# Expert rows of a mixture-of-experts layer: dispatch through a DRAM table in place of selection matrices

## The diff under test

A DRAM table with 320 rows for each of the 8 experts is cleared early in layer 0. After routing, each token row is written to the table twice, at its place in each of its two experts, by six indirect DMAs. For each pair the rows are loaded as plain blocks from the table (for pair i + 1 while pair i is computed), TensorE turns them by transposes, and the result rows are stored back to the table. After the last pair six indirect DMAs gather the two result rows of each token; ScalarE scales one by its gate, VectorE scales the other and adds, and TensorE turns the sum for the residual. The loop over pairs is unrolled, and the class of a pair is one code with one chain of conditions. The selection and gate matrices, the combine and the adds to `mixT` are gone.

```diff
+        def by_code(eng, i, code):
+            c = eng.value_load(cls[0:1, i:i + 1], min_val=0, max_val=8)
+            big = (1, 0, 2) if i < 2 else (0, 1)
+            leaves = [(3 * x + cj + 1, ci, cj) for x, ci in enumerate(big) for cj in range(3 if ci < 2 else 2)]
+            def chain(k):
+                limit, ci, cj = leaves[k]
+                if k == len(leaves) - 1:
+                    code(ci, cj)
+                    return
+                with eng.If(c < limit):
+                    code(ci, cj)
                 with eng.Else():
+                    chain(k + 1)
+            chain(0)
...
+                if l == 0:
+                    pool.wait_ge(s_ones, 12)
+                    pool.wait_ge(s_chunk, POS_WIN[0] + 2)
+                    for a in range(N_CLEAR):
+                        pool.dma_start(xd_rows[a * P:(a + 1) * P, :], zrow).then_inc(s_xd, 16)
...
+            pool.wait_ge(s_xd, 16 * N_CLEAR)
+            pool.wait_ge(s_sel, 3)
+            pool.wait_ge(s_hr, 3)
+            for t, (c0, nt) in enumerate(TILES):
+                for c in range(2):
+                    pool.indirect_dma_start(xd_rows, bass.IndirectOffsetOnAxis(ap=dst[0:nt, 3 * c + t:3 * c + t + 1], axis=0),
+                                            hrow[0:nt, t, :], None).then_inc(s_xd, 16)
...
+            pool.wait_ge(s_route, 2)
+            pool.wait_ge(s_xd, 16 * (N_CLEAR + 6))
+            now = ids_of(0)
+            by_code(pool, 0, lambda ci, cj: load_rows(ci, cj, now))
+            for i in range(PAIRS):
+                if i + 1 < PAIRS:
+                    ahead = ids_of(i + 1)
+                    pool.wait_ge(s_xeT, KT * (i + 1))
+                    by_code(pool, i + 1, lambda ci, cj: load_rows(ci, cj, ahead))
+                pool.wait_ge(s_fr, i + 1)
+                pool.wait_ge(s_fb, i + 1)
+                by_code(pool, i, lambda ci, cj: store_rows(ci, cj, now))
+                now = ahead
+            pool.wait_ge(s_yst, 64 * PAIRS)
+            for t, (c0, nt) in enumerate(TILES):
+                for c, home in enumerate((hrow, frow)):
+                    pool.indirect_dma_start(home[0:nt, t, :], None, xd_rows,
+                                            bass.IndirectOffsetOnAxis(ap=dst[0:nt, 3 * c + t:3 * c + t + 1], axis=0)).then_inc(s_gat[t], 16)
...
             def pack(ci, cj, i):
-                N = places(ci, cj)[3]
-                pe.wait_ge(s_prep, i + 1)
+                blocks = places(ci, cj)[4]
+                pe.wait_ge(s_rows, 64 * (i + 1))
+                if i:
+                    pe.wait_ge(s_fr, i)
+                    pe.wait_ge(s_fb, i)
                 for k in range(KT):
-                    pe.wait_ge(s_fa, KT * i + k + 1)
-                    for t in range(3):
-                        m = mm(ps[:, k, 0:N], hrow[:, t, k * P:(k + 1) * P], Sel[:, t, 0:N], start=(t == 0), stop=(t == 2))
+                    for r in range(len(blocks)):
+                        m = tr(ps[:, k, r * P:(r + 1) * P], hrow[:, r, k * P:(k + 1) * P], ident)
                     m.then_inc(s_xeT, 1)
...
-            def combine(ci, cj, i):
-                blocks = places(ci, cj)[4]
-                pe.wait_ge(s_fr, i + 1)
-                pe.wait_ge(s_fb, i + 1)
-                pe.wait_ge(s_gt, 6 * (i + 1))
-                for k in range(KT):
-                    for r, nr in enumerate(blocks):
-                        m = mm(ps[:, k, 0:NTOK], frow[0:nr, r, k * P:(k + 1) * P], GT[0:nr, r, :], start=(r == 0), stop=(r == len(blocks) - 1))
-                    m.then_inc(s_cb, 1)
+            def sum_rows():
+                pe.wait_ge(s_fr, PAIRS)
+                pe.wait_ge(s_fb, PAIRS)
+                fill(30, 7)
+                for t, (c0, nt) in enumerate(TILES):
+                    pe.wait_ge(s_cmb, t + 1)
+                    for k in range(KT):
+                        m = tr(ps[:, k, c0:c0 + nt], frow[0:nt, t, k * P:(k + 1) * P], ident[0:nt, 0:nt])
+                        if t == 2:
+                            m.then_inc(s_cb, 1)
...
-                gates(ci, cj, i)
-                combine(ci, cj, i)
...
+                    fill(24, 6)
+                    pe.wait_ge(s_hr, 3)
                     pe.wait_ge(s_route, 2)
-                    with pe.Fori(0, PAIRS) as i:
-                        by_pair(pe, *classes(pe, i), lambda ci, cj: experts(ci, cj, i))
+                    for i in range(PAIRS):
+                        by_code(pe, i, lambda ci, cj: experts(ci, cj, i))
+                    sum_rows()
...
+                    for t, (c0, nt) in enumerate(TILES):
+                        act.wait_ge(s_gat[t], 32)
+                        A(hrow[0:nt, t, :], hrow[0:nt, t, :], ACT.Copy, scale=tg[0:nt, t:t + 1]).then_inc(s_g0, 1)
...
-                    for k in range(KT):
-                        dve.wait_ge(s_cb, KT * i + k + 1)
-                        dve.wait_ge(s_fa, KT * (i + 1))
-                        V.tensor_tensor(mixT[:, k, :], mixT[:, k, :], ps[:, k, 0:NTOK], ALU.add).then_inc(s_fa, 1)
...
-                    with dve.Fori(0, PAIRS - 1) as i:
-                        pair(i)
-                    pair(PAIRS - 1, True)
+                    for i in range(PAIRS):
+                        by_code(dve, i, lambda ci, cj: experts(ci, cj, i))
+                    for t, (c0, nt) in enumerate(TILES):
+                        dve.wait_ge(s_g0, t + 1)
+                        V.scalar_tensor_tensor(out=frow[0:nt, t, :], in0=frow[0:nt, t, :], scalar=tg[0:nt, 3 + t:4 + t],
+                                               in1=hrow[0:nt, t, :], op0=ALU.mult, op1=ALU.add).then_inc(s_cmb, 1)
```

More of the change, by code:

```diff
@@ L237, in trunk_kernel @@
         order = sb("order", [P, NE], I32)
+        dst = sb("dst", [P, 6], I32)
+        tg = sb("tg", [P, 6])
         lamw = sb("lamw", [P, 8])
@@ L263, in trunk_kernel @@
         oA = cut(H * NTOK).rearrange("p (h t) -> p h t", h=H)
+        zrow = oA.rearrange("p h t -> p (h t)")[:, 0:D]
         khome = hT[:, :, :].rearrange("p k t -> p (k t)")[:, 0:4 * 512].rearrange("p (a n) -> p a n", a=4)
@@ L293, in trunk_kernel @@
         XE = cut(KT * XN).rearrange("p (k t) -> p k t", k=KT)
-        Sel, SelG = [cut(3 * XN).rearrange("p (a t) -> p a t", a=3) for _ in range(2)]
-        GT = cut(3 * NTOK).rearrange("p (a t) -> p a t", a=3)
         silB = hT
@@ L414, in trunk_kernel @@
         s_mB = sem("gdn_mixed")
-        s_rt = sem("router_logits")
-        s_rtm = sem("router_max")
+        s_rt = sem("router_psum")
         s_rte = sem("router_exp")
-        s_hrT = sem("h_rows_psum")
         s_hr = sem("h_rows")
-        s_sel = sem("experts_chosen")
-        s_pos = sem("slots_counted")
+        s_sel = sem("routing_steps")
         s_route = sem("routing_ready")
         s_tab2 = sem("late_tables_loaded")
[L424 to L427, removed]
+        s_xd = sem("row_store_written")
+        s_rows = sem("pair_rows_loaded")
+        s_yst = sem("expert_rows_stored")
+        s_gat = [sem(f"expert_rows_gathered_{t}") for t in range(3)]
         s_xeT = sem("packed_psum")
@@ L439, in trunk_kernel @@
         s_cb = sem("expert_sum_psum")
-        s_fa = sem("expert_summed")
+        s_g0 = sem("first_rows_scaled")
+        s_cmb = sem("expert_rows_summed")
         s_sil = sem("gate_silu")
@@ L481, in moe_done, with rows_of @@
             return s_chunk, POS_MLP[1] + p + 1 + i * PAIR_POS
[L483 to L488, removed]
-                with eng.Else():
[L490 to L496, removed]
+        xd = nc.dram_tensor("expert_rows", [NE, NTOK, D], F32).ap()
+        xd_rows = xd.rearrange("e s n -> (e s) n")
+        N_CLEAR = NE * NTOK // P
+        def rows_of(e, s0, n):
+            return xd[bass.ds(e, 1)].rearrange("o s n -> (o s) n")[s0:s0 + n, :]
+        def by_code(eng, i, code):
[9 more added lines that the diff above has]
+                    code(ci, cj)
+                with eng.Else():
+                    chain(k + 1)
+            chain(0)
         def wsrc(w, col):
@@ L665, in _, with store @@
             nc.gpsimd.memset(wr[:, KT:, :], 0.0).then_inc(s_ones, 1)
+            nc.gpsimd.memset(zrow, 0.0).then_inc(s_ones, 1)
             pool.wait_ge(s_pt, 16)
-            def store(dst, src):
-                pool.dma_start(dst, src).then_inc(s_out, 16)
+            def store(to, src):
+                pool.dma_start(to, src).then_inc(s_out, 16)
             for l in range(DEPTH):
@@ L710, in _, with load_rows @@
                 store(dl_s[l].rearrange("s h k v -> k s h v"), Ss)
+            pool.wait_ge(s_xd, 16 * N_CLEAR)
[5 more added lines that the diff above has]
+                                            hrow[0:nt, t, :], None).then_inc(s_xd, 16)
+            def load_rows(ci, cj, ids):
+                M, G = SMALL[cj]
+                rb, p0 = places(ci, cj)[0:2]
+                for r, (r0, nr) in enumerate(BIG[ci][1]):
+                    pool.dma_start(hrow[0:nr, r, :], rows_of(ids[0], r0, nr)).then_inc(s_rows, 16)
```

(124 more changed lines are left out.)

## The program it belongs to

```python
def _swiglu(x, w_up, w_down):
    gt, up = jnp.split(x @ w_up, 2, axis=-1)
    return (jax.nn.silu(gt) * up) @ w_down

def _moe_swiglu(x, w_r, b_r, w_up, w_down):      # x: 320 x 1024, w_up: 8 x 1024 x 5632, w_down: 8 x 2816 x 1024
    logits = (x @ w_r + b_r).astype(jnp.float32)
    top_v, top_i = lax.top_k(logits, TOP_K)      # TOP_K = 2
    gates = jax.nn.softmax(top_v, axis=-1)
    gate_e = jnp.sum(jax.nn.one_hot(top_i, N_EXPERTS, dtype=jnp.float32) * gates[..., None], axis=-2).astype(x.dtype)
    y = jnp.zeros_like(x)
    for e in range(N_EXPERTS):
        y = y + gate_e[..., e:e + 1] * _swiglu(x, w_up[e], w_down[e])
    return y
```

## Where the time went without the edit

| what | value |
|---|---|
| median of 3 runs | 2446.11 us |
| profiled execution, its own time | 2438.56 us |
| span of the trace | 2436.1 us |
| PE busy | 2210.7 us, 91% of the span |
| DVE busy / ACT busy / POOL busy | 473.6 / 397.8 / 88.3 us |
| chain that ended last | PE 74%, DVE 8%, DMA 5%, ACT 4%, issue 4% |
| bytes moved by DMA | 486.47 MB, mean 200 GB/s |
| up products of the big experts (L829) | 2816 matmuls, 435.8 us |
| down products of the big experts (L896) | 528 matmuls, 233.0 us |
| packing (L809) | 192 matmuls, 44.3 us |

### One profiled run, no edit

The page is one execution under the profiler, slowest core; times in us unless marked ns, Lnnn a source line. Parts: engine busy times, 40 slices in busy tenths (PEclk is TensorE's granted clock), DMA queues, the critical chain, the costliest instruction groups (busy, mean ns, idle before and its releaser), DMA issues.

```text
span 2436.1 us, 35753 instructions
## 1 busy us (share of the span) xinstructions
PE 2210.7 (91%) x14427; PEld 1594.2 (65%) x14428; DVE 473.6 (19%) x1119; ACT 397.8 (16%) x820; POOL 88.3 (4%) x165
## 2 busy tenths in 40 slices
PE   8997878898999989888788869999799989899996
PEld 5764548766776757645687659964799458737743
DVE  2333215332000024231254230000100010000002
ACT  2114422202000021245221120000100000000002
POOL 0000310000000000013000000000000000000000
PEclk9999889899999999999798979999899999989998
DMA  9536883131333233379501038787387749996991
GB/s 307 154 120 248 305 310 98 40 121 57 125 125 112 85 104 121 106 270 321 193 1 40 35 122 293 278 293 259 133 300 257 299 159 386 393 363 249 353 395 61
DMA packets 217556, 486.47 MB, mean 200 GB/s; under 512 B 15072, under 2 KB 94636, under 8 KB 211218
## 3 DMA queue, kind: packets, MB, share of 16 engines
q1 hardware_dynamic: 203570, 437.10, 50.5%
q0 software_dynamic: 13792, 46.74, 5.7%
HBM read 474.81 MB, written 8.98 MB: 199 GB/s over the span
## 4 chain that ended last, share of the span: by engine, by line
PE 74%; DVE 8%; DMA 5%; ACT 4%; issue 4%; SPq 2%; POOL 0%; DVEq 0%; POOLq 0%; ACTq 0%
PE ps L750 19%; PE ps L829 17%; PE ps L896 9%; PE ps L793 4%; PE ps L866 3%; PE ps L1119 2%; PE ps L809 2%; PE ps L916 2%; PE ps L1036 2%; DMA ring<-in_moe_w_down_dram 2%; DMA ring<-in_moe_w_up_dram 1%; PE ps L734 1%; PE ps L940 1%; PE ps L744 1%; PE ps L725 1%
## 5 line engine op out<-in xcount | busy, mean ns | idle before, releaser
L829 PE MATMUL ps<-region,ring 128*128 128x224 f32 (+1 forms) x2816 | 435.8, 315 | 6.0 <-DMA ring<-in_moe_w_up_dram 6.0
L829 PEld LDWEIGHTS ps<-region,ring 128*128 128x128 f32 x2816 | 423.7, 191 | 26.3 <-issue 24.5
L750 PE MATMUL ps<-hT,ring 128*128 128x320 f32 x1472 | 398.4, 434 | 5.3 <-ACT hT L1461 5.3
L750 PEld LDWEIGHTS ps<-hT,ring 128*128 128x128 f32 x1472 | 280.3, 191 | 122.5 <-ACT hT L1461 5.9
L896 PE MATMUL ps<-ring,big 128*128 128x512 f32 (+1 forms) x528 | 233.0, 597 | 7.4 <-DMA ring<-in_moe_w_down_dram 7.4
L896 PEld LDWEIGHTS ps<-ring,big 128*128 128x128 f32 (+1 forms) x528 | 93.6, 181 | 138.5 <-issue 125.9
L2220 DVE TENSOR_TENSOR big<-hT,ps 128x896 f32<-128x896 f32 (+3 forms) x24 | 19.9, 827 | 476.2 <-PE ps L829 476.2
L744 PE MATMUL ps<-mean,onesm 128*128 128x128 f32 x738 | 102.8, 293 | 4.0 <-ACT ctmp L1542 1.7
L744 PEld LDWEIGHTS ps<-mean,onesm 128*128 128x128 f32 x738 | 95.3, 205 | 11.4 <-issue 4.1
L793 PE MATMUL ps<-big,ring 128*128 128x320 f32 x352 | 95.3, 433 | 1.0 <-DVE big L2194 1.0
L866 PE MATMUL ps<-ring,region 128*32 128x256 f32 (+2 forms) x960 | 86.8, 418 | 0.0
(11 more groups left out here) (346 smaller groups left out, 2112.2 us busy)
## 6 DMA issues: line engine op xcount, KB each, us to landing
ring<-in_moe_w_up_dram SPq DMA_DIRECT2D x144, 1024.0 KB, 8.1
ring<-in_moe_w_down_dram SPq DMA_DIRECT2D x80, 1024.0 KB, 9.9
ring<-in_ada_w_dram SPq DMA_DIRECT2D x48, 1024.0 KB, 6.8
region<-in_cache_v_dram SPq DMA_DIRECT2D x128, 256.0 KB, 5.2
ring<-in_w_in_dram SPq DMA_DIRECT2D x28, 1024.0 KB, 5.4
ring<-in_moe_w_up_dram SPq DMA_DIRECT2D x32, 768.0 KB, 5.7
ring<-in_dense_w_up_dram SPq DMA_DIRECT2D x22, 1024.0 KB, 5.1
region<-in_cache_k_dram POOLq DMA_DIRECT2D x64, 256.0 KB, 3.9
```

What stands on the lines that cost most here:

```text
L750: m = mm(ps[:, b + o, 0:n], w[:, k, o * P:(o + 1) * P], rhs[:, k, 0:n], start=(first and k == 0), stop=(last and k == nk - 1))
L829: m = mm(ps[:, 2 * part + t // 2, 256 * (t % 2):256 * (t % 2) + n], w[:, kk, t * P:(t + 1) * P], XE[:, k, t0:t0 + n], start=(k == 0 and t ...
```

## Expected

TensorE was taken to pace the first, second and fourth pairs, the weight stream the third. Seams -62, start +7, row traffic +6, end +17 and clearing +1 gave -31 us: 2415 us, range 2392 to 2438.

## Timing with the edit

Run time stayed within half a per cent, down by 0.43%.

The changed kernel took 2433.25 us (median of 5 runs, 2431.39 to 2440.0), the kernel before, measured beside it, 2445.23 us (median of 5 runs, 2442.91 to 2448.54). The ratio is 0.9957, 95% interval 0.9939 to 0.9974: about 12 us faster, where 31 were forecast.

A forecast was written before the change was run, and what follows sets the result against it.

The forecast's parts named there:

- the last term of the sum: Clearing the table early, 10.5 MB under PE-bound work, was taken to cost 1 us.
- The seams: Between pairs, last down to first up product: dropping gates, combine, adds leaves about 13 us each, saving 62 us.
- one price for a jump: In each seam, a jump to new code was put at about 5 us; it had cost up to 9.43.
- The start of the first pair: Before the first pair: packing shrinks by 8 us, but rows go out and come back; 7 us net cost.
- The way to a slower kernel that the prediction named: Six scatters and six gathers, about 8 us each in series on GpSimd, end near 2465 us; chance of slower 0.11.
- Row traffic inside the pairs: About 1.5 MB of rows inside the third pair costs 4 us, and row traffic in the fourth 2 us.
- The end: After the last pair, the 11.83 us combine becomes store, gather, scale, add and turn, about 30 us: 17 net.

## Looking back

### Why the prediction was only partly right

**The main cause of the small gain is the clearing of the table.** The change saved what it was built to save, but it lost 27.8 us in the profiled executions long before the experts: the router began at 1442.6 us instead of 1414.8. With the clearing alone added to the kernel before, the time rose from 2441.22 to 2468.34 us. With the clearing merely issued ahead of the first pages of cached keys, the changed kernel took 2408.73 us, 32.5 less than the kernel before beside it.

**The step that failed** is the last term of the sum: clearing 10.5 MB early, under work that TensorE bounds, was taken at 1 us and cost 27.8. Where the bytes pass early the price was right. Issued at 64 us they passed at 393 GB/s under 46 us of unbroken products, and the router began as early as in the kernel before. What was not read was where the transfers really start and who waits for their end. GpSimd's queue held them behind a load of cached keys that waits for the value rows, until 180.87 us; and their zero source lies in the space of the attention output, so ScalarE, arriving at 195.9 us, idled until 220.9. Both facts stood in the full change, though not in the excerpt shown above: the block's place behind `pages(0)`, which loads those key pages, and a new wait on `s_xd`, the clearing's semaphore, before ScalarE's write to `oA`, the attention output. With the zeros kept elsewhere and the clearing left late, the kernel took 2422.4 us: the wait was gone, but the router was still 10.9 us late, because the clearing then shared the DMA with weight loads that TensorE needed at once (15.1 us from issue to landing, against 6.7 with the clearing issued first).

**The seams** (from the last down product of one pair to the first up product of the next) were forecast to save 62 us by dropping gates, combine and adds and by packing with 16 transposes. They saved 58.1: the mechanism was right. Two seams came out at 10.8 and 11.0 us, where 13 was forecast. The third took 20.9, since the pair behind it runs the second class and TensorE jumps over the first class's code. In the kernel with the clearing issued first this seam took 20.3 us, and 10.4 with that class's code placed right behind the test. The forecast had one price for a jump, 5 us, for every seam.

**The start of the first pair**, where the token rows go out to the table and come back, was put at 7 us net and measured 8.8. The six indirect stores took about 0.95 us each on GpSimd, with 0.3 us between them, and had landed 9.1 us after the issue of the last; the row loads landed 8.8 us after the last of them was issued. The way to a slower kernel that the prediction named, 8 us for each indirect transfer in series on GpSimd, did not come about.

**Row traffic inside the pairs** was put at 6 us, 4 of them in the third pair; the four pairs together grew by 2.3. In the third pair, where DMA sets the end, the rate rose from 382 to 392 GB/s and carried the rows, and the pair took 168.4 us instead of 167.7.

**The end** was put at 17 us net: about 30 us in series for store, gather, scale, add and turn, in place of the combine of 11.83 (the difference is 18, not 17). The chain from the store to the last of the turns took 23.0 us (2370.1 to 2393.1), and the way from the last down product to the last layer norm grew by 10.4. The last layer norm and output, for which the sum had no term, grew by 4.4, at a granted clock of 0.68 there against 0.76 before; whether the clock is the cause was not tested.

Without the clearing term the measured changes add up to -58.1 + 8.8 + 2.3 + 10.4 + 4.4 = -32.2 us; the forecast for them was -32. That they meet so closely is partly luck: the seams saved 3.9 us less than forecast, the start cost 1.8 more and the last layer norm 4.4 more, while the pairs cost 3.7 less and the end 6.6 less. The direction was right, and 2433.25 us lies inside the range of 2392 to 2438, but the gain was 12 us for 31.

### What to carry to other kernels

A transfer "early and under other work" has a price only once two things are read: what stands ahead of it in its issuing engine's queue, and which engine waits for its completion because source or destination shares space with something else. Look for the new wait in the diff and for the time at which its engine arrives there in the trace; here 10.5 MB cost nothing at 64 us, and at 181 us 10.9 us by their traffic alone and 27.8 with the wait for their source. In a chain of conditions, it pays to let the class that really occurs follow its test directly, for each pair by itself: for one pair it was worth 9.9 us here.

### What the runs showed of the hardware

A jump over one class's code cost TensorE 9.9 us: in the changed kernel with its clearing issued first, the seam before the fourth pair took 20.3 us with the jump and 10.4 without. With it the chain of waits has two stalls of TensorE, 11.43 us ahead of the 16 transposes and 3.23 us behind the first three of them; without it one, of 4.94 us, close to the 5 us that the forecast gave every jump. The Trainium skill, page Runtime: NRT & Kernel Launch, section Instruction fetch mechanics, states that instructions are prefetched in sequence and that a taken branch outside the current window has to wait for its target's page; the traces agree in that the gap shrank when the jump was taken out. The packets of the instruction queue q8, 16 KB each, fit it too. With the jump four of them started in the seam before TensorE's second stall ended, at 2140.9, 2147.0, 2147.9 and 2153.1 us, and the stalls ended at 2151.44 and 2155.54; without it one did, at 2141.7, and TensorE went on at 2145.36. For which engine these packets came is not shown.
